# One step less between the dot, the weight and the sum of an expert slot in a hybrid decoder layer

## The diff under test

ScalarE takes a step's beats in that same step, after VectorE's dots of it, and TensorE takes those of the step before. `Mixing.later` keeps one step's beats over instead of one list for each lag, and at the start of `choose`, where everything kept over is caught up, ScalarE has none left. The number of slots, the ring of 9 and the 4 diagonals stay. The same line changes in all five stage functions:

```diff
-        self.total, self.granted, self.over = total, 0, {1: [0], 2: [0, 0]}
+        self.total, self.granted, self.over = total, 0, 0
...
-    def later(self, beats, lag):
-        line = self.over[lag] + list(beats.values())
-        self.over[lag] = line[len(beats):]
+    def later(self, beats):
+        line = [self.over] + list(beats.values())
+        self.over = line.pop()
         return dict(zip(beats, line))
 
-    def leftover(self, lag):
-        n, self.over[lag] = sum(self.over[lag]), [0] * lag
+    def leftover(self):
+        n, self.over = self.over, 0
         return n
...
-        act_beats, pe_beats = mix.later(beats, 1), mix.later(beats, 2)
+        act_beats, pe_beats = beats, mix.later(beats)
...
         @block.tensor
         def _(pe):
-            mix.pe(pe, mix.leftover(2) + upto(0, 10))
+            mix.pe(pe, mix.leftover() + upto(0, 10))
 
         @block.scalar
         def _(act):
-            mix.act(act, mix.leftover(1))
             for g, (a, b) in enumerate(((0, 3), (3, 8))):
                 mix.act(act, upto(a, b))
```

## The program it belongs to

```python
def peer(xn, w_pq, sub_keys, expert_u, expert_v):
    q = (xn @ w_pq).reshape(B, L, PEER_HEADS, 2, PEER_HALF)
    s = jnp.einsum('blhpc,hpkc->blhpk', q, sub_keys)
    sv, si = lax.top_k(s, PEER_TOPK)
    cand = (sv[..., 0, :, None] + sv[..., 1, None, :]).reshape(B, L, PEER_HEADS, PEER_TOPK * PEER_TOPK)
    cv, ci = lax.top_k(cand, PEER_TOPK)
    experts = i1 * N_KEYS + i2
    gates = jax.nn.softmax(cv, axis=-1)
    # per token p, for its 128 experts e
    h = jnp.einsum('ped,pd->pe', expert_u[eb], xb)
    return jnp.einsum('pe,ped->pd', jax.nn.gelu(h, approximate=False) * gb, expert_v[eb])

def reference(...):
    proj = rms_norm(h, attn_norm) @ w_in
    y_gdn = gdn_mixer(...)      # chunked gated delta rule
    y_mla = mla_mixer(...)      # latent attention
    h = h + jnp.concatenate([y_gdn, y_mla], axis=-1) @ w_out
    h = h + peer(rms_norm(h, ffn_norm), w_pq, sub_keys, expert_u, expert_v)
    return h[:, N_META:]
```

## Baseline

| | before |
|---|---|
| median of 3 runs | 2171.02 us (2170.97 to 2179.92) |
| the profiled execution's own time | 2170.6 us |
| its span | 2168.8 us |
| granted clock of TensorE, mean | 0.894 |
| busy: TensorE | 1738.6 us (80%) |
| busy: DVE | 1218.0 us (56%) |
| busy: ScalarE | 602.4 us (28%) |
| busy: GpSimd | 626.5 us (29%) |
| HBM over the span | 274 GB/s |

### Profiler output for the unedited kernel

The page is one execution under the profiler, slowest core; times in us unless marked ns, Lnnn a source line. Parts: engine busy times, 40 slices in busy tenths (PEclk is TensorE's granted clock), DMA queues, the critical chain, the costliest instruction groups (busy, mean ns, idle before and its releaser), DMA issues. The chain is left out here.

```text
span 2168.8 us, 20713 instructions
## 1 busy us (share of the span) xinstructions
PE 1738.6 (80%) x6523; PEld 1050.0 (48%) x6523; DVE 1218.0 (56%) x2816; ACT 602.4 (28%) x1608; POOL 626.5 (29%) x531
## 2 busy tenths in 40 slices
PE   7868847897577998998689899967578777787786
PEld 6658725775225654766346566622233333333332
DVE  4246653138995545776475344899555554555554
ACT  3112232122234624242358423322211111111111
POOL 0000000003242323222144223334355545555451
PEclk9959975798788999999899999988799999999999
DMA  4200000237787978675589789978699999999997
GB/s 164 74 1 1 1 30 0 107 129 286 302 347 308 361 288 324 224 267 194 185 324 343 306 337 346 330 304 359 250 420 421 421 421 421 421 421 421 421 421 299
DMA packets 88206, 596.25 MB, mean 275 GB/s; under 512 B 11268, under 2 KB 14468, under 8 KB 16952
## 3 DMA queue, kind: packets, MB, share of 16 engines
q0 software_dynamic: 73728, 536.90, 62.5%
q1 hardware_dynamic: 13240, 57.46, 7.3%
q10 hardware_dynamic: 1152, 0.81, 0.1%
HBM read 593.04 MB, written 2.10 MB: 274 GB/s over the span
## 5 line engine op out<-in xcount | busy, mean ns | idle before, releaser
L189 POOL DMA_INDIRECT ring<-in_expert_uv,idx x272 | 324.6, 1194 | 1204.5 <-PE acc L235 587.8
L235 PE MATMUL acc<-ring,diag 128*128 128x512 f32 x1088 | 533.0, 637 | 101.0 <-ACT diag L224 81.2
L1606 PE MATMUL acc<-big_ring,big_diag 128*128 128x512 f32 x960 | 462.4, 639 | 150.9 <-ACT big_diag L1593 150.9
L1570 DVE CUSTOM_DVE_ANT_0 big_ring<-big_ring,y 128x1024 f32<-128x1024 f32 x240 | 293.8, 1225 | 277.5 <-DMA big_ring<-in_expert_uv,stage 277.5
L1606 PEld LDWEIGHTS acc<-big_ring,big_diag 128*128 128x128 f32 x960 | 190.4, 204 | 422.8 <-issue 223.5
L235 PEld LDWEIGHTS acc<-ring,diag 128*128 128x128 f32 x1088 | 212.9, 204 | 352.1 <-issue 349.4
L1551 POOL DMA_INDIRECT big_ring<-in_expert_uv,stage x240 | 297.0, 1237 | 276.1 <-PE acc L1606 229.7
L200 DVE CUSTOM_DVE_ANT_0 ring<-ring,y 128x1024 f32<-128x1024 f32 x272 | 322.0, 1222 | 52.2 <-DMA ring<-in_expert_uv,idx 50.3
L1589 ACT ACTIVATE big_acts<-big_dots 128x4 f32<-128x4 f32 x60 | 12.3, 205 | 500.5 <-DVE big_dots L1570 500.5
L1406 PE MATMUL key_banks<-xnT,w_blocks 128*128 128x256 f32 x512 | 119.3, 388 | 1.6 <-DVE xnT L1450 1.6
L217 ACT ACTIVATE acts<-dots 128x2 f32<-128x2 f32 x136 | 27.4, 201 | 305.3 <-DVE dots L200 197.4
(11 more groups left out here) (283 smaller groups left out, 1902.3 us busy)
## 6 DMA issues: line engine op xcount, KB each, us to landing
w_blocks<-in_w_in SPq DMA_DIRECT2D x18, 1024.0 KB, 6.7
w_blocks<-in_w_pq SPq DMA_DIRECT2D x16, 1024.0 KB, 4.9
w_blocks<-in_w_out SPq DMA_DIRECT2D x8, 1024.0 KB, 7.9
ring<-in_expert_uv,idx POOLq DMA_INDIRECT x272, 7.9
big_ring<-in_expert_uv,stage POOLq DMA_INDIRECT x240, 27.5
h<-in_x SPq DMA_DIRECT2D x4, 512.0 KB, 6.4
keysT<-in_keysT SPq DMA_DIRECT2D x2, 1024.0 KB, 4.8
out<-h SPq DMA_DIRECT2D x4, 512.0 KB, 3.1
```

What stands on the lines that cost most here:

```text
L189: pool.indirect_dma_start(self.ring[:, k, :], None, self.uv, row).then_inc(self.full[k], 16)
L235: mm = pe.matmul(self.acc[:, a * 512:(a + 1) * 512], self.diag[:, i % DRING, :], self.ring[:, k, D + a * 512:D + (a + 1) * 512], start=Fal ...
L1570: dve.tensor_tensor_reduce(out=ring[:, k, 0:D], in0=ring[:, k, 0:D], in1=xn[:, tt, :], scale=1.0, scalar=0.0, op0=ALU.mult, op1=ALU.add, a ...
L1606: mm = pe.matmul(acc[:, n * 512:(n + 1) * 512], diag[:, k, :], ring[:, k, D + n * 512:D + (n + 1) * 512], start=False, stop=False, skip_gr ...
```

## Forecast, written ahead of the run

From 560 to about 1400 us no single engine bounds throughout: TensorE where stages are dense, elsewhere a DVE, ScalarE, TensorE chain; then a DMA-bound rest. Terms -15, +10, +6, +10 sum to +11 us: 2182 us, range 2155 to 2206.

## On the chip

The edit cost 1.4% of the run time.

The changed kernel took 2201.59 us (median of 4, 2198.24 to 2203.91) against 2171.56 us: ratio 1.0137, 95% interval 1.0118 to 1.0155. It is 30 us slower, clear of noise. The profiled execution's span is 2202.1 us, the mean granted clock 0.887 (before 0.894).

What follows compares the result with a forecast made beforehand.

Steps and rivals of the forecast that it cites:

- The credit for earlier gathers: Threaded stretch: GpSimd gathers about two slots earlier, DVE's 37.9 us of row waits shrink, half at most on the path: -15 us.
- the stretch of the forecast: From 560 to about 1400 us, where the layer's own stages run with 204 expert slots threaded through them.
- The cost on the other side: Order added in ScalarE's queue: +10 us in delta rule levels, +6 us at stage ends, +10 us in scoring, projection and attention.
- Delta rule: In about 11 levels with a pair, the slot's ScalarE work runs ahead of TensorE's copy, delaying it 0.9 us: +10 us.
- Ends of stages: At the ends of six stages ScalarE must follow the last dots before the barrier, about 1.4 us each less overlap: +6 us.
- Projection, scoring and attention: In these stages the lost step of slack leaves ScalarE's copies late: +10 us by estimate.

## Looking back

### Why the prediction was right in direction and wrong in size

The forecast was 11 us slower, made of +26 us for lost distance between the engines and -15 us for earlier gathers. Measured were 30 us slower.

1. **The main cause, as measured.** What made the kernel slower is the loss of one step of slack between DVE's dots, ScalarE's diagonals and TensorE's sums: where a stage has no other work to cover the shorter distance, TensorE or DVE now waits for ScalarE. TensorE's idle time for a diagonal rose from 81.2 to 100.9 us over the kernel. Two runs show it stage by stage: with TensorE alone put back two steps behind the dots in the projection, the kernel took 2193.97 us instead of 2201.59, and the projection 133.7 us instead of 143.8 (before 133.3), of which 3.45 us are a pair of slots that goes to the next stage. With the old order in the delta rule alone it took 2196.68 us, and a level with a pair of slots 8.85 us instead of 9.59.

2. **The credit for earlier gathers was the step that failed first.** It was said that DVE's waits for rows would shrink, and that half of them at most, 15 us, lay on the path. They did shrink, from 52.2 to 33.1 us over the whole kernel, and in the stretch of the forecast from 37.9 to 22.9 us. That is a fall of 15 us, so the credit counted as much as the whole fall. But 16.5 of the 19 us lay in scoring and choosing, and there DVE then waited 15.0 us more for the scores (28.2 instead of 13.2 us): it was early for work that was not ready. With a ring of 7 rows instead of 9, which takes the earlier gathers away again (56.7 us of idle time), the changed kernel became about 9 us slower (2210.7 us). That prices 23.6 us of waiting at about 9 us, and the 19 us of this change at 7 or so, by estimate; the forecast had some 6 to 8 us too much.

3. **The cost on the other side was too small.** The forecast had 26 us. If the gathers gave back 7 to 9 us, 37 to 39 us were spent (an estimate, as it takes the two to add up). Term by term, where the measured stage times are net of what the gathers gave back in them:
   - Delta rule, where the slot's work on ScalarE now runs ahead of a copy that TensorE needs: forecast 0.9 us for each of 11 levels, +10 us. Measured 9.59 - 8.85 = 0.74 us in a level, 7.5 us of TensorE's waiting for the copy, stage +7.7 us. The mechanism and nearly the size were right. With ScalarE alone put back one step there, the wait for the copy was 0.
   - Ends of stages: forecast 1.4 us each, +6 us in all. The output projection alone lost 4.2 us, because the square, the table load (1.28 us) and the root of the norm stood behind the last slots in ScalarE's queue. With these last slots put behind the norm the stage took 68.0 us again, together with two other corrections. The forecast looked at the barrier, not at what ScalarE still owed DVE ahead of it.
   - Projection, scoring and attention: forecast +10 us together, as ScalarE's late copies. Measured 7.1 + 5.2 + 2.9 = 15 us, with the one pair of slots that changed stages set right. For the projection the mechanism was another one: with ScalarE left in the same step and TensorE moved back, all of the stage's loss came back. The forecast counted what the lost step does to ScalarE's copies, and had no term for TensorE waiting for a diagonal itself. The slots leave three of the 20 steps of that stage without a pair, and behind two of them 6.2 us of chain stood against 3.5 us of TensorE's work (2.63 us of waiting each), behind the third there were 0.63 us. TensorE was busy for 98.32 of 100 us in the middle of that stage, so it could make up for none of this.
   - Outside these stages the forecast had nothing. It took the stretch with threaded slots to end at about 1400 us; in the kernel before it ends at 1547.9. The first part of the tokens took 4.3 us more, of which 2.4 us came before any threaded slot and are not the change's, and the last loops 1.9 us more.

   The total fell inside the forecast's range, 2155 to 2206 us, but that does not bear out the sum: of its terms only that of the delta rule came out near its size.

4. **What stays open.** With three of the places put right (TensorE's step in the projection, ScalarE's in the delta rule, the norm ahead of the last slots in the output projection) the kernel took 2191.02 us, still 18 us more than the kernel before beside it. The rest lies in the remaining steps of the delta rule (2 to 3 us in the traces), in the attention, scoring and choosing and in the first part, and was not isolated. In the kernel before, the last product of the scores (L1417) starts 120.0 us into scoring and choosing, and in the changed one 118.7 us into it, so what that stage lost was lost behind it. The single totals also scatter by 1 to 9 us within a kernel, up to 15 us with the ring of 7, and the first projection, which the change does not touch, by 3.9 us between kernels; the stage times carry the argument, not the last microseconds of a median. With the old order in the projection alone the stage got its 9 us back but the total only 3.

5. **Other causes.** Crowding by earlier gathers is not the cause: fewer rows in flight made the kernel slower. The granted clock is not the cause in the projection, where it was 0.95 before and after. Over the whole span it was 0.894 and 0.887; in the last loops, where it fell from 0.93 to 0.91, it may hold a part of the 1.9 us, and in the delta rule (0.93 and 0.92) and the attention (0.94 and 0.92) no run separates it from the waits. TensorE's busy time grew there by 1.5 and 1.4 us, which bounds its part by estimate.

The Trainium skill, in "Perfetto Trace Analysis", section "Tensor Engine Instruction (MATMUL, LD_WEIGHTS)", calls ScalarE's execution queue a strict FIFO. This case's trace agrees: in a level of the delta rule the copy that TensorE waited for began at 902.02 us, behind the slot's last diagonal, and 1.84 us after the matmuls that it copies had begun, where 1.10 us were enough in the kernel before.

### What to carry to other kernels

In a software pipeline over several engines, count for each consumer how much work of its own lies between the producer's start and its own need, and count it behind the emptiest step, not the mean one: 6.9 us of cover was enough for a chain of 6.2 us, 3.5 us behind a step without slots was not. In a stage where an engine is nearly always busy every wait of that engine is lost outright: the projection's three waits, 5.9 us in all, are most of its loss of 7.1 us. And a wait that a change will shorten is credit only for the part that falls and lies on the path; a run that takes the same credit away by another means (here two rows of the ring) prices it: 23.6 us of DVE's waiting were worth about 9 us. Look also where an engine that is let go earlier will wait next: here 16.5 us less for rows became 15.0 us more for scores in the same stage.

### What was not expected of the hardware

The first projection, with the same instructions in every kernel here and no gathers beside it, took 94.4 to 98.3 us. That is a scatter of 3.9 us in one early stage, as large as several of the effects looked for, and it is seen only when the stages are timed apart.
